# The prompt passes the layer first, and its expert rows are gathered and used between the blocks of the sample's projection

## The chip, the cores and the metric

The program runs on the 8 cores of one Trainium2 chip, one copy on each core, with nothing exchanged between them. The metric is the device time of the slowest core. The inputs are the same as those of the reference; each core writes its own share of the tokens.

## What is computed

One encoder layer is applied to two batches with the same weights: a prompt of 256 tokens and a sample of 1024 tokens, 1024 features wide. Both batches go through the same steps and don't depend on one another.

```
h   = rms_norm(x, norm_mix_w)
q, k, v, z, xBC, dt = split(h @ w_in)                # w_in: 1024 x 3088 columns
att = neighbourhood_attention(q, k, v, rpb)          # 8 heads of 64, window 8 rows x 16 columns, learned bias
ssd = rms_norm((scan_forward + scan_backward + d_skip * x) * silu(z), ssd_norm_w)
      # x, B, C = silu(conv5(xBC)); step sizes softplus(dt + dt_bias)
x   = x + concat(att, ssd) @ w_out
hf  = rms_norm(x, norm_ffn_w)
qry = hf @ w_query                                   # 8 heads x 2 halves x 128
s   = qry against 128 keys per half; top 16 of each half, top 16 of the sums -> 16 experts of 16384 per head
x   = x + sum over heads and experts of gelu(hf . u[expert]) * softmax(s) * v[expert]
y   = rms_norm(x, norm_final_w)
```

All inputs are fp32. Per token 8 x 16 = 128 experts are read, each a row of 8 KB (1024 values of u, 1024 of v).

## The kernel before

**How the work is divided.** Each core owns 32 tokens of the prompt (CH_P) and 128 of the sample (CH_S). The scan and the attention need keys, values and states of other cores' tokens, and every core works them out for itself: it projects the columns of all tokens, each core's chunk with a halo of 2 tokens on either side for the convolution. That makes 288 columns for the prompt (8 chunks of 36), 1056 for the sample (8 of 132), 1344 in all (COLS).

**Stages.** The program is a row of stages; each is one block in which every engine has a stream of instructions of its own in the order in which they are written, joined by semaphores. A stage ends with a barrier over all engines (the records with L124 are the first after one). SyncE (SP) issues the transfers in the order of its stream; the gathers are issued by GpSimd (POOL). Nothing is scheduled by a planner: the order is the text's.

1. `project_in`. h of all tokens is formed and split into a high and a low part (`pi_h_hi`, `pi_h_lo`, type fp32r). Then come 25 blocks of 128 output columns, in the order of the list BLOCKS. For a block the weights (128 x 1024, 512 KB, `pi_wraw`) are split into a high part by ScalarE (L344) and a low part by VectorE (L390), and TensorE adds three products, high by high, high by low, low by high (L271), 8 steps deep, with 3 x 448 moving columns for blocks x and B, 2 x 442 for k and v, one matmul of 256 for q, z and C, of which only the core's own tokens are wanted. The sum (`pi_acc`, two buffers) is taken and scaled by VectorE (L400), and for x, B, C convolved by it (L417, L419) and put through silu by ScalarE (L350). The step sizes dt come first and are worked through in between (L292 to L301 on TensorE).
2. `attention`. Ten units, eight heads of the sample (576 keys) and two groups of the prompt (256 keys): scores and bias (L577), exponential, a turn (L594), the weighted sum (L606). SP loads the biases three units ahead, and behind them what later stages need (L563).
3. `ssd` part 1 (from L751; it loads `sd_drow` and `sd_nrow`, L774 and L775, as its first act) and part 2 (from L942): the scan of both batches.
4. `project_out_and_peer` (from L1052). The output projection (L1032), norms, queries (L1166), then ten units of 16 picks each, in the order of the list UNITS: eight of the sample, one head each for 128 tokens, and two of the prompt, four heads each for 32 tokens, so that all 128 partitions are filled. For a unit: scores (L1177, for the prompt L1182), top 16 in two halves (VectorE, L1342 to L1381), then per pick one gather of 128 rows of 8 KB (L1139), the dot product with u (L1390), gelu and gate (ScalarE, L1273 and L1276), a diagonal matrix of the weights (L1282), and two matmuls of 512 columns with it that add the weighted v to the output (`spread_pick`, L1194). A ring of 8 buffers (RING) holds the gathered rows, 4 places in `pr_rows` and 4 in the tile of `w_out`, whose name they bear in the records. So 160 gathers of 1.05 MB.

Each fp32 matmul is two records on TensorE, each fp32r matmul one.

```
UNITS = [("s", 0), ("s", 1), ("s", 2), ("s", 3), ("p", 0), ("s", 4), ("s", 5), ("s", 6), ("s", 7), ("p", 1)]
...
            for p in range(PICKS):
...
                if p >= RING:
                    pool.wait_ge(spread, p - RING + 1)
                pool.indirect_dma_start(out=rows(p), out_offset=None, in_=experts,
```

## Time and profile before

| | us |
|---|---|
| median of 3 runs (lowest, highest) | 900.37 (897.98, 905.25) |
| span of the profiled execution, slowest core (core 4) | 894.6 |
| the other seven cores, spans | 874.8 to 884.5 |

| engine, core 4 | busy us | share of the span | instructions |
|---|---|---|---|
| PE (TensorE, matmul) | 736.7 | 82% | 2713 |
| DVE (VectorE) | 498.4 | 56% | 1355 |
| ACT (ScalarE) | 251.0 | 28% | 602 |
| POOL (GpSimd) | 229.5 | 26% | 183 |

The span is shown in 40 slices of 22.4 us; each digit is a busy share in tenths, PEclk the TensorE clock that was granted, in tenths of full speed, DMA the mean busy share of the core's 16 DMA engines:

```profile
PE   5899999999898997987877787868787877667676
DVE  5889814665334344476464655556474755656454
PEclk9999989999958789989789998989888988888989
DMA  7511101223216007699999999999999999999994
```

The first ten or so slices are the projection: TensorE is busy, the DMA engines hardly. Slices 11 to 15 are attention and scan. From slice 17 on the gathers run, with the DMA engines busy all the time. The dot products with the gathered rows and the matmuls with the diagonal matrices are the largest groups of VectorE and TensorE.

### The profile page before, as it was taken

The numbers are of one execution on the slowest core, as the hardware profiler recorded it, in microseconds if no ns is written. First come the engines' busy times: TensorE is split into PE (matmuls) and PEld (weight loads), VectorE is DVE, ScalarE is ACT, GpSimd is POOL, SyncE is SP. The second block draws the span as 40 slices with busy tenths as digits, with TensorE's granted clock in tenths as the row PEclk, the third lists the DMA queues.
The fourth block names the chain that finished last, engine by engine and source line by source line (L and its number), as shares of the span: only waits on it lengthen the run. The fifth ranks groups of instructions, "written<-read, shape, count | busy, mean of one in ns | idle before, by whom it ended". The sixth has DMA issues, their size and how long they took to land.

```text
span 894.6 us, 8499 instructions; the slowest of 8 cores (874.8 to 894.6 us)
## 1 busy us (share of the span) xinstructions
PE 736.7 (82%) x2713; PEld 459.5 (51%) x2713; DVE 498.4 (56%) x1355; ACT 251.0 (28%) x602; POOL 229.5 (26%) x183
## 2 busy tenths in 40 slices
PE   5899999999898997987877787868787877667676
PEld 4789999999755574554333333423143333223211
DVE  5889814665334344476464655556474755656454
ACT  6332221122233432232213222322223231222233
POOL 3400000000000400034333434334433335334440
PEclk9999989999958789989789998989888988888989
DMA  7511101223216007699999999999999999999994
GB/s 231 177 61 48 48 23 48 71 64 119 72 41 224 25 1 239 256 310 338 305 326 335 346 341 330 342 333 342 335 334 339 338 317 336 338 336 337 341 351 191
DMA packets 35516, 207.79 MB, mean 232 GB/s; under 512 B 5104, under 2 KB 5360, under 8 KB 14736
## 3 DMA queue, kind: packets, MB, share of 16 engines
q0 software_dynamic: 23040, 167.78, 55.0%
q1 hardware_dynamic: 12432, 39.48, 13.4%
q8 instruction: 21, 0.34, 0.2%
q14 instruction: 23, 0.19, 0.1%
HBM read 206.59 MB, written 0.66 MB: 232 GB/s over the span
## 4 chain that ended last, share of the span: by engine, by line
DMA 23%; PE 17%; issue 7%; POOL 5%; ACT 4%; DVE 4%; POOLq 0%; DVEq 0%
DMA pr_rows<-in_experts,pr_idx 12%; PE y_s L1194 12%; DMA w_out<-in_experts,pr_idx 11%; DVE pr_junk L1390 3%; POOL pr_rows L1139 3%; POOL w_out L1139 2%; ACT pr_a L1276 2%; PE y_p L1032 2%; PE y_p L1194 1%; PE y_s L1032 1%; ACT pr_diag L1282 1%; PE pr_q_ps L1166 1%; ACT pr_a L1273 1%; ACT L1273 0%; PE pr_s_ps L1177 0%
## 5 line engine op out<-in xcount | busy, mean ns | idle before, releaser
L1194 PE MATMUL y_s<-w_out,pr_diag 128*128 128x512 f32 x256 | 136.5, 694 | 56.3 <-ACT pr_diag L1282 56.3
L1194 PE MATMUL y_s<-pr_rows,pr_diag 128*128 128x512 f32 x256 | 136.0, 692 | 41.3 <-ACT pr_diag L1282 41.3
L1390 DVE SCALAR_TENSOR_TENSOR pr_junk<-w_out,hf 128x1024 f32<-128x1024 f32 x80 | 97.5, 1225 | 112.5 <-DMA w_out<-in_experts,pr_idx 112.5
L1139 POOL DMA_INDIRECT pr_rows<-in_experts,pr_idx x80 | 101.2, 1265 | 215.2 <-PE y_s L1194 83.1
L1390 DVE SCALAR_TENSOR_TENSOR pr_junk<-pr_rows,hf 128x1024 f32<-128x1024 f32 x80 | 97.0, 1225 | 82.2 <-DMA pr_rows<-in_experts,pr_idx 81.6
L1139 POOL DMA_INDIRECT w_out<-in_experts,pr_idx x80 | 97.3, 1216 | 150.6 <-PE y_s L1194 102.8
L1194 PEld LDWEIGHTS y_s<-w_out,pr_diag 128*128 128x128 f32 x256 | 55.8, 224 | 129.2 <-issue 67.5
L271 PE MATMUL pi_acc<-pi_h_hi,pi_w_hi 128*128 128x448 f32 (+2 forms) x376 | 105.3, 357 | 13.4 <-ACT pi_w_hi L344 9.9
L1194 PEld LDWEIGHTS y_s<-pr_rows,pr_diag 128*128 128x128 f32 x256 | 55.2, 221 | 117.8 <-issue 67.0
L271 PE MATMUL pi_acc<-pi_h_lo,pi_w_hi 128*128 128x448 f32 (+2 forms) x376 | 104.2, 354 | 0.1
L271 PE MATMUL pi_acc<-pi_h_hi,pi_w_lo 128*128 128x448 f32 (+2 forms) x376 | 103.5, 352 | 0.0
L271 PEld LDWEIGHTS pi_acc<-pi_h_hi,pi_w_hi 128*128 128x128 f32 x376 | 72.0, 193 | 19.1 <-ACT pi_w_hi L344 9.9
L271 PEld LDWEIGHTS pi_acc<-pi_h_lo,pi_w_hi 128*128 128x128 f32 x376 | 72.4, 193 | 5.2 <-issue 0.7
L271 PEld LDWEIGHTS pi_acc<-pi_h_hi,pi_w_lo 128*128 128x128 f32 x376 | 72.1, 192 | 5.0 <-DVE pi_w_lo L390 0.5
L344 ACT ACTIVATE pi_w_hi<-pi_wraw 128x1024 fp32r<-128x1024 f32 x25 | 26.5, 1059 | 116.9 <-PE pi_acc L271 116.9
L1273 ACT ACTIVATE pr_a<-pr_dots 128x4 f32<-128x4 f32 (+2 forms) x46 | 9.3, 203 | 167.0 <-DVEq L1393 166.9
L551 POOL COPY at_vpT<-vT 128x256 f32<-128x256 f32 x4 | 1.4, 394 | 205.4 <-POOLq L124 205.4
L1244 ACT ACTIVATE pr_qT<-pr_q_ps 128x160 f32<-128x160 f32 (+2 forms) x18 | 5.2, 287 | 137.9 <-PE pr_q_ps L1166 137.9
L1194 PE MATMUL y_p<-pr_rows,pr_diag 128*32 128x512 f32 x64 | 33.1, 677 | 11.4 <-ACT pr_diag L1282 11.4
L1282 ACT ACTIVATE pr_diag<-consts,pr_a 128x128 f32<-128x128 f32 x128 | 41.1, 390 | 1.1
L1194 PE MATMUL y_p<-w_out,pr_diag 128*32 128x512 f32 x64 | 32.0, 652 | 9.7 <-ACT pr_diag L1282 9.7
L419 DVE SCALAR_TENSOR_TENSOR xcT<-pi_xp,pi_taps,xcT 128x1344 f32<-128x1344 f32 x24 | 38.9, 1619 | 0.8
(252 smaller groups left out, 859.0 us busy)
## 6 DMA issues: line engine op xcount, KB each, us to landing
pi_wraw<-in_w_in SPq DMA_DIRECT2D x25, 512.0 KB, 3.4
xcT<-in_xT SPq DMA_DIRECT2D x8, 672.0 KB, 5.5
wq_late<-in_w_query SPq DMA_DIRECT2D x10, 512.0 KB, 16.9
w_out<-in_w_out SPq DMA_DIRECT2D x8, 512.0 KB, 7.3
bias<-in_bias_s SPq DMA_DIRECT2D x8, 288.0 KB, 2.9
wq<-in_w_query SPq DMA_DIRECT2D x4, 512.0 KB, 9.4
pr_rows<-in_experts,pr_idx POOLq DMA_INDIRECT x80, 10.2
w_out<-in_experts,pr_idx POOLq DMA_INDIRECT x80, 10.1
```

The lines of the kernel that those rows point to most:

```text
L271: mm = pe.matmul(acc[:, acc_at(b), s * 512:s * 512 + tn], w[i][:, b % 2, k * P:(k + 1) * P], hT[j][:, k, t0:t0 + tn], start=(k + n == 0), ...
L344: act.activation(w[0][:, b % 2], wraw[:, b % WB], ACT.Copy).then_inc(w_hi, 1)
L419: ins = dve.scalar_tensor_tensor(out, xp[:, j:j + width], tap[j], out, ALU.mult, ALU.add)
L1032: mm = pe.matmul(y[:, h * 512:(h + 1) * 512], mixT[:, k, u * P:(u + 1) * P], w[:, k, h * 512:(h + 1) * 512], start=(k == 0), stop=(k == KD ...
L1139: pool.indirect_dma_start(out=rows(p), out_offset=None, in_=experts, in_offset=bass.IndirectOffsetOnAxis(ap=idx[:, n, j:j + 1], axis=0), b ...
L1166: mm = pe.matmul(q_ps[:, i % 2, 0:hi], wq_at(b)[:, k * P:(k + 1) * P], hT[:, k, 0:hi], start=(k == 0), stop=(k == KD - 1))
L1194: mm = pe.matmul(y[u][0:m, h * 512:(h + 1) * 512], diag[:, p % RING, 0:m], rows(p)[:, D + h * 512:D + (h + 1) * 512], start=(n == same[0] ...
L1244: act.activation(qT[:, b, lo:hi], q_ps[:, i % 2, lo:hi], ACT.Copy).then_inc(q_ready, 1)
L1273: own.link(act.activation(a[:, n, js[0]:js[-1] + 1], dots[:, n, js[0]:js[-1] + 1], ACT.Gelu))
L1276: own.add(act.activation(a[:, n, j:j + 1], a[:, n, j:j + 1], ACT.Copy, scale=gate[:, n, j:j + 1]))
L1282: act.activation(diag[:, p % RING, 0:m], eye, ACT.Copy, scale=a[:, n, j:j + 1]).then_inc(diag_ready, 1)
L1390: own.add(dve.scalar_tensor_tensor(junk[:, p % 2], rows(p)[:, 0:D], 1.0, hf[:, u], ALU.mult, ALU.mult, accum_out=dots[:, n, j:j + 1]))
```

## The change

The prompt leaves the stages above and gets stages of its own ahead of them; its two units of ten go out of `attention` and out of the retrieval. In order:

1. `project_prompt`: 24 blocks over the prompt's 288 columns, with the same three products (q, z and C now with 168 moving columns, the core's own tokens; L275). Four weight buffers and four sums instead of two. The dt columns are 16 fp32 matmuls of 32 output columns, four side by side. In the same stage the sample is normed for later: its squares (ScalarE), their sums (9 fp32 matmuls of one column for each of 8 slices, `squares_summed`), then, one slice per block from block 13 on, `normalise` and `split` on VectorE and `high_sample` on ScalarE. The sample's x is loaded twice for it.
2. `attention` for the prompt's two units; SP issues 19 loads of 512 KB in it (`w_out`, the own x, ten of the sixteen blocks of `w_query`, these into the buffers of the later gathers).
3. `ssd` for the prompt.
4. `retrieve_prompt`: output projection, 16 blocks of queries with 32 moving columns, scores and the first half of the top 16.
5. `project_sample`: 14 blocks (x, B, k, v of the sample, 3 x 352 and 2 x 298 columns), and 48 fp32 matmuls for dt, four side by side. Between them the prompt's 32 picks: gathers into a ring of 5 (`PromptPicks`), dots, weights, and `spread_pairs`, in which two picks are added by 4 fp32 matmuls, each into 32 rows of the output.
6. `attention`, `ssd` and `project_out_and_peer` for the sample alone, with 128 gathers. q, z and C of the sample's own tokens are worked out in step 1 with the prompt's.

```diff
--- before.py
+++ after.py
-OWN_MM = 256
+PROMPT_W = S_AT + WIDE_S
+SAMPLE_W = COLS - S_AT
...
-BLOCKS = [("dt", 0), ("x", 0), ("v", 0), ("x", 1), ("v", 1), ("x", 2), ("v", 2), ("x", 3), ("v", 3), ("B", 0),
-          ("z", 0), ("k", 0), ("B", 1), ("z", 1), ("k", 1), ("C", 0), ("q", 0), ("k", 2), ("C", 1), ("q", 1),
-          ("z", 2), ("q", 2), ("k", 3), ("z", 3), ("q", 3)]
+PROMPT_BLOCKS = [("x", 0), ("k", 0), ("x", 1), ("q", 0), ("x", 2), ("k", 1), ("x", 3), ("q", 1), ("B", 0),
+                 ("v", 0), ("B", 1), ("z", 0), ("C", 0), ("v", 1), ("C", 1), ("z", 1), ("k", 2), ("q", 2), ("k", 3),
+                 ("q", 3), ("v", 2), ("z", 2), ("v", 3), ("z", 3)]
+SAMPLE_BLOCKS = [("k", 0), ("x", 0), ("k", 1), ("x", 1), ("k", 2), ("x", 2), ("k", 3), ("x", 3), ("v", 0),
+                 ("B", 0), ("v", 1), ("B", 1), ("v", 2), ("v", 3)]
...
-UNITS = [("s", 0), ("s", 1), ("s", 2), ("s", 3), ("p", 0), ("s", 4), ("s", 5), ("s", 6), ("s", 7), ("p", 1)]
...
+def weave(main, *sides):
+    sides = list(sides)
+    for n in main:
+        for _ in range(n or 0):
+            while sides:
+                if next(sides[0], "end") != "end":
+                    break
+                sides.pop(0)
+    for side in sides:
+        for _ in side:
+            pass
...
+def project_prompt(nc, xT, norm_col, w_in, conv_w, conv_b, dt_bias, a_log, consts, mask_p, direction, pick_of,
...
+                sp.wait_ge(summed, b - WB + 1)
+                sp.dma_start(wraw[:, b % WB], w_in[w_block(*PROMPT_BLOCKS[b])]).then_inc(w_ins[b % WB], 16)
+                if XS <= b - 3 < KD:
+                    load_xs(b - 3)
+                if 12 <= b < 15:
+                    load_xs(b - 4)
+                if 19 <= b < 24:
+                    load_xs(b - 8)
...
+            def squares_summed(k):
+                pe.wait_ge(s_squared, k + 1)
+                if k == 0:
+                    pe.matmul(sums_s, cm[0:1, C_GT], cm[0:1, C_IDENT, 0:NT], start=True, stop=False)
+                for i in (NT - 1, *range(NT - 1)):
+                    at, n = TILES[i]
+                    mm = pe.matmul(sums_s[0:n, i:i + 1], sq_s[:, k % 2, at:at + n], cm[:, C_ONES, 0:1],
+                                   start=False, stop=(k == KD - 1 and i == NT - 2))
+                mm.then_inc(s_summed, 1)
...
+            def high_sample(k):
+                n = KD + k
+                act.wait_ge(s_normed, k + 1)
+                act.activation(hS[0][:, k], xs[:, n % XS], ACT.Copy).then_inc(s_hi, 1)
...
+            def normalise(k):
+                n = KD + k
+                dve.wait_ge(xs_in[n % XS], 16 * (n // XS + 1))
+                if k == 0:
+                    dve.wait_ge(s_rstd, 1)
+                dve.scalar_tensor_tensor(xs[:, n % XS], xs[:, n % XS], ncol[:, k:k + 1], rstd_s[:, 0:SAMPLE_W],
+                                         ALU.mult, ALU.mult).then_inc(s_normed, 1)
+            def split(k):
+                n = KD + k
+                dve.wait_ge(s_hi, k + 1)
+                dve.wait_ge(squared, KD)
+                dve.tensor_tensor(hS[1][:, k], xs[:, n % XS], hS[0][:, k].bitcast(F32), ALU.subtract).then_inc(s_split, 1)
...
+                if 0 <= b - RAW_AT - 1 < KD:
+                    split(b - RAW_AT - 1)
+                if 0 <= b - RAW_AT < KD:
+                    normalise(b - RAW_AT)
...
+class PromptPicks:
+    RING = 5
+    PICKS = 2 * TOPK
+    def __init__(self, sb, sem, io, xo):
+        self.rows = sb("pq_rows", [P, self.RING, 2 * D])
...
+def retrieve_prompt(nc, mixT, w, w_in, wq_in, xo_in, norm_ffn, w_query, keysT, cm, sel, pq):
...
+            for u in range(2):
+                for i in range(HEADS):
+                    b = u * HEADS + i
+                    pe.wait_ge(wq_in[b], 16)
+                    for k in range(KD):
+                        mm = pe.matmul(q_ps[:, u, i * CH_P:(i + 1) * CH_P], wq[:, b % WQ_P, k * P:(k + 1) * P], hT[:, k],
+                                       start=(k == 0), stop=(k == KD - 1))
+                    mm.then_inc(q_block, 1)
+                pe.wait_ge(q_ready, u + 1)
+                for j in range(4):
+                    for z in range(2):
+                        mm = pe.matmul(s_ps[32 * j:32 * j + CH_P, u, z * NKEY:(z + 1) * NKEY], qT[:, u, 2 * j + z],
+                                       keys[:, 2 * (4 * u + j) + z], start=True, stop=True)
+                mm.then_inc(scored, 1)
...
+def project_sample(nc, w_in, dt_bias, a_log, mask_s, between, experts, cm, sel, taps, bias, hS, xc, kT, vT, dt, adt, wst, grow, pq):
...
+    STEPS = [1, 1, 1, 2, 1, 2, 1, 1, 1, 2, 1, 2, 1, 0]
...
+                if p >= pq.RING:
+                    pool.wait_ge(pq.spread, 4 * ((p - pq.RING) // 2 + 1))
...
+            def spread_pairs():
+                yield
+                for r in range(PAIRS):
+                    pe.wait_ge(pq.diag_ready, 2 * r + 2)
+                    for q in range(2):
+                        at = (2 * r + q) % pq.RING
+                        for i in range(2):
+                            g = 2 * q + i
+                            pe.matmul(y_p[32 * g:32 * g + CH_P], pq.diag[:, at], pq.rows[:, at, D + i * 512:D + (i + 1) * 512],
+                                      start=(r == 0), stop=(r == PAIRS - 1)).then_inc(pq.spread, 1)
+                    yield
...
+                    for k in range(KD):
+                        mm = products(b, k)
+                        if b and k == KD // 2 - 1:
+                            yield STEPS[b - 1]
...
+            weave(blocks(), spread_pairs())
...
+            def dots():
+                pq.top.second_half(dve, picks, 0, pq.s[:, 0])
+                pq.top.gates(dve, picks, 0)
+                yield
+                for r in range(PAIRS):
+                    for p in (2 * r, 2 * r + 1):
+                        n, j = divmod(p, TOPK)
+                        dve.wait_ge(pq.row_in[p % pq.RING], 16 * (p // pq.RING + 1))
+                        u_row = pq.rows[:, p % pq.RING, 0:D]
+                        picks.add(dve.scalar_tensor_tensor(u_row, u_row, 1.0, pq.hf[:], ALU.mult, ALU.mult,
+                                                           accum_out=pq.dots[:, n, j:j + 1]))
+                    picks.wait()
...
+                kept = prompt.enter_context(ExitStack())
...
+                w_p = right(prompt, "w_out_p", [P, KD, D])
+                loads = [*((w_p[:, k], w_out[k], w_out_in[k]) for k in range(KD)), (pq.xo[:], x_own[:, 1], xo_in)]
+                loads += [(wq[:, b], w_query[b], wq_in[b]) for b in range(2 * pq.RING)]
+                attention(nc, "p", qT, kT_p, vT_p, bias_p, mixT_p, cm, loads)
+                halves = [(i * HALF_P, HALF_P) for i in range(2)]
+                ssd(nc, "p", xc_p, OWN_AT + OWN_P0, halves, cT, zT, d_row, ssd_norm, cm, dt_p, adt_p, wst_p,
+                    dirw[:, :, OTHERS_S:OTHERS], grow_p, mixT_p, lambda: ([], lambda pe: None))
+                kept.close()
+                retrieve_prompt(nc, mixT_p, w_p, w_out_in, wq_in, xo_in, norm_ffn, w_query, keysT, cm, sel, pq)
+            xc = left(parts, "xcT", [P, N_CONV, SAMPLE_W])
+            kv = ctx.enter_context(ExitStack())
+            kT, vT = left(kv, "kT", [P, 4, KV_S]), left(kv, "vT", [P, 4, KV_S])
+            project_sample(nc, w_in, dt_bias, a_log, mask_s, between, experts, cm, sel, taps, bias, hS, xc, kT, vT,
+                           dt_s, adt_s, wst_s, grow_s, pq)
```

**VectorE, the second half of project_prompt.** Before, in the middle of the projection (`pi_w_lo` the low part of a block's weights, `pi_acc` the sum on TensorE's side, `xcT` the convolution's output):

```order
L417 TENSOR_SCALAR xcT<-pi_xp,pi_taps 128x1344
L419 SCALAR_TENSOR_TENSOR xcT<-pi_xp,pi_taps,xcT 128x1344 x4
L400 TENSOR_TENSOR vT<-pi_acc,pi_rstd 128x884
L390 TENSOR_TENSOR pi_w_lo<-pi_wraw,pi_w_hi 128x1024
L400 TENSOR_TENSOR pi_xp<-pi_acc,pi_rstd 128x1344
L390 TENSOR_TENSOR pi_w_lo<-pi_wraw,pi_w_hi 128x1024
L417 TENSOR_SCALAR xcT<-pi_xp,pi_taps 128x1344
L419 SCALAR_TENSOR_TENSOR xcT<-pi_xp,pi_taps,xcT 128x1344 x4
L400 TENSOR_TENSOR vT<-pi_acc,pi_rstd 128x884
L390 TENSOR_TENSOR pi_w_lo<-pi_wraw,pi_w_hi 128x1024
```

After, from the block C 1 of `project_prompt` on (`pp_` its tiles; `ps_x` a slice of the sample's x, `hS_hi` and `hS_lo` its high and low part):

```order
L439 TENSOR_SCALAR cT<-pp_xp,taps 128x168
L441 SCALAR_TENSOR_TENSOR cT<-pp_xp,taps,cT 128x168 x4
L464 TENSOR_TENSOR hS_lo<-ps_x,hS_hi 128x1056
L457 SCALAR_TENSOR_TENSOR ps_x<-ps_x,pp_ncol,pp_rstd_s 128x1056
L425 TENSOR_TENSOR zT<-pp_acc,pp_rstd 128x168
L421 TENSOR_TENSOR pp_w_lo<-pp_wraw,pp_w_hi 128x1024
L464 TENSOR_TENSOR hS_lo<-ps_x,hS_hi 128x1056
L457 SCALAR_TENSOR_TENSOR ps_x<-ps_x,pp_ncol,pp_rstd_s 128x1056
L447 TENSOR_TENSOR kT_p<-pp_acc,pp_rstd 128x256
L421 TENSOR_TENSOR pp_w_lo<-pp_wraw,pp_w_hi 128x1024
L464 TENSOR_TENSOR hS_lo<-ps_x,hS_hi 128x1056
```

Before, the work between two splits of weights was of the block itself. After, two operations of 1056 columns on the sample stand between them, and the low part (`pp_w_lo`) is queued behind them.

**SP, from the end of the projection to the scan.** Before, in `attention` and `ssd`:

```order
L561 DMA bias<-in_bias_s 128x576 x5
L561 DMA bias<-in_bias_p 128x256 x2
L563 DMA xo<-in_x_own 128x2048
L563 DMA wq<-in_w_query 128x1024 x4
L563 DMA keys<-in_keysT 128x2048
L563 DMA iota<-in_iota 128x54
L563 DMA pick_of<-in_pick_of 128x32
L563 DMA wrow<-in_norm_final 128x1024
L517 UNCONDITIONAL_BRANCH
L772 UNCONDITIONAL_BRANCH
L774 DMA sd_drow<-in_d_row 128x512
L775 DMA sd_nrow<-in_ssd_norm 128x512
```

After, in the attention and the scan of the prompt (`pq_rows` holds the blocks of `w_query`):

```order
L569 DMA at_bias_p<-in_bias_p 128x256 x2
L571 DMA w_out_p<-in_w_out 128x1024 x8
L571 DMA xo_p<-in_x_own 128x1024
L571 DMA pq_rows<-in_w_query 128x1024 x10
L541 UNCONDITIONAL_BRANCH
L749 UNCONDITIONAL_BRANCH
L751 DMA sd_drow_p<-in_d_row 128x512
L752 DMA sd_nrow_p<-in_ssd_norm 128x512
```

Before, 16 loads stood ahead of the two rows that `ssd` needs (`sd_drow`, `sd_nrow`), and the first seven, the biases, each waited for a buffer that the sample's heads freed one by one. After, 21 loads stand ahead of them, none of which waits for a buffer, and only the prompt's two units are between.

**TensorE, inside a block of the sample's k or v.** Before, the matmuls of the projection were interrupted at one place, by the sums of the step sizes:

```order
L271 MATMUL pi_acc<-pi_h_hi,pi_w_hi 128x442 x2
L271 MATMUL pi_acc<-pi_h_lo,pi_w_hi 128x442 x2
L271 MATMUL pi_acc<-pi_h_hi,pi_w_lo 128x442 x2
L292 MATMUL dt_cum_ps<-dt_adt_btw,consts 128x56
L294 MATMUL dt_cum_ps<-adt,xcT 128x8 x7
L297 MATMUL dt_cum_ps<-adt,xcT 128x8 x4
L299 MATMUL dt_cum_ps<-adt,consts 128x8 x2
L301 MATMUL dt_cum_ps<-adt,consts 32x8 x2
L271 MATMUL pi_acc<-pi_h_hi,pi_w_hi 128x448 x3
```

After, in block 2 of `project_sample` (`ss_narrow` the sum of a k block, `ss_y_p` the prompt's output, `pq_diag` the diagonal matrices):

```order
L1247 MATMUL ss_narrow<-hS_hi,ss_w_hi 128x298 x2
L1247 MATMUL ss_narrow<-hS_lo,ss_w_hi 128x298 x2
L1247 MATMUL ss_narrow<-hS_hi,ss_w_lo 128x298 x2
L1290 MATMUL ss_y_p<-pq_rows,pq_diag 32x512 x4
L1247 MATMUL ss_narrow<-hS_hi,ss_w_hi 128x298 x2
L1247 MATMUL ss_narrow<-hS_lo,ss_w_hi 128x298 x2
L1247 MATMUL ss_narrow<-hS_hi,ss_w_lo 128x298 x2
```

Now four matmuls of 32 rows by 512 columns stand in the middle of the block, on a semaphore that ScalarE raises when the weights of two picks are ready; they stand once or twice in each of blocks 2 to 13.

## Rows read from the trace of the kernel before

**Rows 1.** The cores: span and mean granted TensorE clock.

```profile
core 4: 894.6 us, clock 0.893
core 5: 880.5 us, clock 0.919
```

**Rows 2.** Stretches: length, busy PE, PEld, DVE, ACT, POOL, granted clock, DMA share, GB/s.

```profile
46.50:238.60 192.10, 191.87 (x1040) 177.58 (x1039) 114.98 (x115) 42.44 (x41) 0.00 (x0) 0.98 0.18 60
240.00:294.80 54.80, 47.10 (x232) 30.89 (x233) 22.91 (x52) 19.05 (x47) 1.42 (x4) 0.68 0.35 119
294.80:339.50 44.70, 42.17 (x174) 29.55 (x175) 15.63 (x21) 18.04 (x29) 10.30 (x8) 0.84 0.04 12
339.50:357.30 17.80, 14.57 (x70) 8.82 (x68) 9.87 (x18) 4.30 (x12) 0.00 (x0) 0.94 0.95 291
...
402.70:882.50 479.80, 364.51 (x909) 159.45 (x908) 273.02 (x989) 126.98 (x415) 189.95 (x152) 0.88 0.98 336
...
114.00:116.00 2.00, 2.00 (x7) 1.81 (x6) 0.00 (x0) 1.87 (x4) 0.00 (x0) 0.50 0.86 260
```

**Rows 3.** TensorE in order of time, fp32r: start, us, line, tiles, columns, count.

```profile
9.95 1.49 PE L271 MATMUL pi_acc<-pi_h_hi,pi_w_hi 128*128 128x448 f32 x3 [9.95 <-ACT pi_w_hi L344]
...
120.38 0.78 PE L271 MATMUL pi_acc<-pi_h_hi,pi_w_hi 128*128 128x448 f32 x3
120.99 0.78 PE L271 MATMUL pi_acc<-pi_h_lo,pi_w_hi 128*128 128x448 f32 x3
...
236.81 0.28 PE L271 MATMUL pi_acc<-pi_h_hi,pi_w_hi 128*128 128x256 f32 x1
236.92 0.28 PE L271 MATMUL pi_acc<-pi_h_lo,pi_w_hi 128*128 128x256 f32 x1
```

**Rows 4.** TensorE in order of time, fp32, two records for each matmul.

```profile
110.40 1.69 PE L294 MATMUL dt_cum_ps<-adt,xcT 128*128 128x8 f32 x14
111.94 1.04 PE L297 MATMUL dt_cum_ps<-adt,xcT 128*128 128x8 f32 x8
112.83 0.92 PE L299 MATMUL dt_cum_ps<-adt,consts 128*128 128x8 f32 x4
113.68 0.38 PE L301 MATMUL dt_cum_ps<-adt,consts 32*32 32x8 f32 x4
...
346.11 7.13 PE L1032 MATMUL y_s<-w_out,mixT 128*128 128x512 f32 x16
...
472.71 2.34 PE L1166 MATMUL pr_q_ps<-hT,wq_late 128*128 128x160 f32 x16
...
532.43 1.88 PE L1194 MATMUL y_s<-pr_rows,pr_diag 128*128 128x512 f32 x4
534.24 0.65 PE L1182 MATMUL pr_s_ps<-keys,pr_qT 128*32 128x128 f32 x16
```

**Rows 5.** Groups by line and form: busy us, mean ns; idle before them, releaser.

```profile
L390 DVE TENSOR_TENSOR pi_w_lo<-pi_wraw,pi_w_hi 128x1024 fp32r<-128x1024 f32 x25 | 30.4, 1218 | 4.3 <-ACT pi_w_hi L344 4.0
...
L344 ACT ACTIVATE pi_w_hi<-pi_wraw 128x1024 fp32r<-128x1024 f32 x25 | 26.5, 1059 | 116.9 <-PE pi_acc L271 116.9
...
L1273 ACT ACT_TABLE_LOAD x11 | 14.1, 1283 | 0.2
```

**Rows 6.** Transfers: tiles, queue, count, KB each, median us to landing.

```profile
wq_late<-in_w_query SPq DMA_DIRECT2D x10, 512.0 KB, 16.9
w_out<-in_w_out SPq DMA_DIRECT2D x8, 512.0 KB, 7.3
...
sd_drow<-in_d_row SPq DMA_DIRECT2D x1, 256.0 KB, 3.2
...
pr_rows<-in_experts,pr_idx POOLq DMA_INDIRECT x80, 10.2
```

1724 lines of the change are left out of this document (970 added, 754 removed).

## Prediction, made before the changed kernel was run

> **What bounds the kernel now.** The list of the cores comes first: the slowest, core 4, takes 894.6 us at a clock of 0.893, its neighbour 880.5 at 0.919 [rows 1]. The median of the runs is 900.37, 5.8 us above this span; I sum against the span and add 5.8 at the end.
>
> The table of stretches then shows that no single engine bounds the kernel [rows 2]. From 46.5 to 238.6 us TensorE is busy for 191.87 of 192.1 us and the DMA engines for 0.18 of them: TensorE bounds the projection. From 402.7 to 882.5 it is the reverse: DMA share 0.98, 336 GB/s, and each engine idle a quarter of the time or more. One gather moves 1.05 MB, which at 336 GB/s is 3.12 us; 160 of them are 499 us, about the length from the first gather to the last. Between the two lie attention and scan, 240 to 357 us, where PE is "busy" but waits in short chains, with a granted clock of 0.68 and 0.84.
>
> So the change moves transfers from where they are the bound to where the engines for them idle. The saving is sure; the question is what the separate pass costs. The split matmuls themselves cost TensorE about what they did, so the cost lies in the new stages' waits and small matmuls.
>
> **What it saves.** 32 gathers fewer at 3.12 us: -100 us. Two of ten attention units, both with 256 keys, not 576: 54.8 us for ten makes 4 us each (estimate), -8, and +1.5 since the first biases are no longer loaded early. In the scan the prompt's share of 44.7 and of 17.8 us [rows 2]: -10 and -4, estimates by its share of the columns. Sum -120.5. The stretch from 240 us to the end, 654.6 now, becomes 534. The change gains only if all that stands ahead of the sample's attention ends before 360.5 us; today that is 240.
>
> **project_prompt.** An fp32r product of 448 columns takes 0.206 us (0.61 for three), one of 256 columns 0.117 [rows 3]; by a line between the two, 288 columns take 0.132. Then 6 blocks x and B of 24 products are 19 us, 8 of k and v at 256 columns 22.5. For the 10 blocks q, z, C the width is 168, and no row shows fp32r there. The bounds are the 256 row (0.117, no more than that for less work) and the fp32 row with 160 columns, two records of 0.137 for a matmul, 0.274 [rows 4]: 28 to 66 us. The squares' sums are 8 x 9 fp32 matmuls of one column, two records each at 0.110 (the small sums of rows 4, 0.110 at L294), 16 us. dt and the spreading of the norm 6 and the start 17 are estimates: today's first product begins at 9.95 us [rows 3], and x and weights land slice by slice after it. TensorE alone: 109 to 146.
>
> But from block 13 to 20 it is not TensorE that sets the pace. Per block VectorE and ScalarE pass one slice around: `normalise` 1.3, `high_sample` 1.1, then on ScalarE, behind it, the block's high part 1.06, VectorE's low part 1.22, `split` 1.25 (from the 1024-column operations, 1.06 and 1.22 [rows 5], by length). Each waits for the one before; they sum to 5.9, with semaphores 6.2 us a block, where the products take 2.8. What was hidden under 10 us of products per block today has no cover. Eight blocks are 27 us more: 134 at the lower price, and about 150 at the upper, where half the blocks are themselves 6.6 long. I take the middle, **142**, and 1.5 for the barrier.
>
> **Attention and scan of the prompt.** The attention has two units and nothing to overlap: 15 us (three units' worth). The scan begins with the rows `sd_drow` and `sd_nrow`, which today land 3.2 us after their issue [rows 6], with the queue empty. Now 19 loads of 512 KB are ahead of them, 10 MB, at 340 GB/s 29 us. That these queue is seen in the same group: `wq_late` lands after a median of 16.9 us, `w_out` after 7.3, where a free queue needs about 3. The scan waits until about 30 us after the start of attention, part 1 ends at 38, part 2 at 48, with barriers **50.5**. If the rows did not queue: 39.
>
> **retrieve_prompt.** 8 us to the first query, then 128 fp32 matmuls of 32 columns, 256 records. The rows for small fp32 matmuls give two prices: 0.110 in the run at L294, and 0.23 (0.92 for four, L299) once the clock had fallen; at 114 to 116 us the stretch shows a granted clock of 0.50, after 3.6 us of such small matmuls [rows 2, 4]. The level is 1.2 instead of 2.4 GHz. Twice 0.110 is 0.22. So 28 to 55 us for the queries and 41 to 67 for the stage. I take **54**: small matmuls have lowered the clock here, but nothing shows for how long.
>
> **project_sample.** 8 blocks of 48 products at 298 columns (0.136) 52.4, 6 blocks of 72 at 352 (0.161) 69.6: 122 us. dt: 48 fp32 matmuls of 352 columns, in four column groups. One fp32 record of 512 columns is 0.445 (7.13 for 16), and in the prompt's scores 16 records in four groups take 0.65 us together, 0.04 each, against 0.110 for a single narrow one [rows 4]: the groups run side by side. Then dt is 96 x 0.306 / 4 = 7 us, sums and turns 4. Each of 16 pairs: 8 records x 0.445 / 4 plus 0.2 to fill, 1.1 us, 17.6 in all. TensorE's work 151.
>
> Ahead of the pair stands a wait for the weights, and behind it the rest of the block: a late weight stops the projection. The weights come from VectorE's dots and ScalarE's gelu, which shares ScalarE with silu of the x and B blocks, each change of function a table load of 1.28 us [rows 5]. Two loads and the queue of high parts for six blocks, about 20 us in all (estimate). The gathers themselves land in 10.2 us [rows 6] with a ring of 5 and some 10 us between pairs; they fit. **172.5** with barrier.
>
> By the Trainium skill, page "TensorEngine Tiling (Array Packing)", section "Tiling Modes", changing the tiling mode drains TensorE. The pairs do so 32 times. In the trace L1182 (128*32) starts at 534.24, when the wide matmuls before it end at 532.43 + 1.88 = 534.31 [rows 4]: no drain is seen there. By the page the sum would be some 5 us higher (32 x 0.16, an estimate from it and the 0.28 us of one product less its 0.12).
>
> **Sum.** 142 + 1.5 + 50.5 + 54 + 172.5 = 420.5 against 240: +180.5, less 120.5, **+60**. The span becomes 954.6 us, the time **960**. With the low ends of the two stages in doubt (134 and 41): 939; with the high ones (150 and 67): 981.
>
> **The rivals.**
> - *Faster: TensorE stays fed.* With four weight buffers VectorE and ScalarE may run ahead, so that the slices hide, the rows land early, the clock stays full and the picks never wait: 110 + 1.5 + 39 + 41 + 152 = 343.5. Then -17: 884. It decides at 360.5 us for the start of the sample's attention. For it: TensorE is fed without a gap today. Against it: its blocks are 10 us long today, 2.8 in the new stage, and the three chains (slices, rows, attention) are in the order of the text.
> - *Within 1%.* Half of these waits vanish: 118 + 1.5 + 48 + 41 + 155 = 363.5, time 903.
> - *Slower still: the 32-column matmuls do not run side by side when 512 or 352 columns wide.* A pair costs 8 x 0.445 = 3.56, +39, dt 29 instead of 7, +22: 1021. For it, no row shows wide ones in groups; against it, the scores' 0.65.
> - *The saving fails*, because the gathers of the sample are then bound elsewhere: 128 gathers still need 400 us at 336 GB/s, and VectorE's 273 us of 480 would fall too. I see nothing for it; it sits in the upper range.
>
> **How the numbers follow.** A change of 1%, 9 us, is about what a measurement of this kernel can tell from none. Forecast 0.70, its own range 939 to 981. TensorE fed 0.12. Within 1% 0.08. Not side by side, or the saving fails, 0.10. The range 898 to 990 leaves out the first rival (0.12) and most of the last. Faster 0.12, same 0.08, slower 0.80.
>
> **What would show it.** The stretches of the new stages: project_prompt ends at 134 to 150 us, with PE idle on VectorE's low part (`pp_w_lo`) in its last third; L751's row lands some 30 us after the attention's start and VectorE or PE waits for it; the queries of `retrieve_prompt` run at a clock of 0.5 to 0.7; in `project_sample` PE waits before L1290 for ScalarE. The sample's attention starts near 420 us, and from there to the end there are 534. I am wrong if it starts before 360, or if the last stretch is not 120 us shorter.

## The result and the profile after

The changed kernel takes 1021.27 us (median; 1016.81 to 1023.83) where the kernel before takes 902.81 beside it: ratio 1.132, 95% interval 1.126 to 1.137. It is slower by 118 us. The forecast had slower, by 60 us, and a range that ended at 990: the side is right, the size and the range are wrong. Times of runs are medians over all executions; in some executions the cores of one die are granted a lower clock and take some per cent longer, and the ratios and their intervals leave these out.

The page of the changed kernel, its span of 1014.9 us in 40 slices (25.4 us each), against the same lines of before:

```profile
PE   5899865269979979997988747667777677876785
PEclk8676976576559989999799968997889898878778
DMA  8533354803118567883524989997999999999994
```

Slices 1 to 6 are `project_prompt`, with a clock of 0.6 to 0.9 where the projection before had 0.98; slices 10 to 12, at 0.5 to 0.6, are mostly the queries of the prompt; the gathers of the sample run from slice 24 to the end.

The same by stretches of core 4 (stretch, length, busy PE, PEld, DVE, ACT, POOL, granted clock, DMA share, GB/s), beside [rows 2]:

```profile
0.00:163.50 163.50, 129.35 (x780) 120.75 (x780) 91.90 (x149) 65.32 (x79) 0.20 (x4) 0.78 0.46 147
163.50:185.00 21.50, 7.03 (x60) 4.64 (x60) 3.88 (x13) 4.22 (x9) 0.00 (x0) 0.50 0.84 249
185.00:217.00 32.00, 17.62 (x48) 9.75 (x48) 3.91 (x8) 6.44 (x9) 2.36 (x4) 0.54 0.49 170
...
238.70:297.00 58.30, 57.16 (x288) 56.05 (x288) 5.18 (x40) 2.52 (x7) 0.00 (x0) 0.50 0.17 55
...
312.00:476.00 164.00, 149.38 (x981) 132.16 (x980) 112.28 (x255) 71.17 (x136) 31.94 (x27) 0.97 0.66 234
...
584.30:1002.00 417.70, 303.24 (x728) 140.38 (x728) 228.68 (x849) 109.06 (x348) 154.49 (x128) 0.84 0.96 322
```

Step by step, from the first matmul of each stage on that core:

| step | forecast us | measured us | difference |
|---|---|---|---|
| project_prompt, to the first matmul of the prompt's attention (165.3) | 143.5 | 165.3 | +21.8 |
| attention and scan, to the output projection (228.8) | 50.5 | 63.5 | +13.0 |
| retrieve_prompt, to the first load of project_sample (298.15) | 54 | 69.4 | +15.4 |
| project_sample, to the sample's attention (476.7) | 172.5 | 178.5 | +6.0 |
| from there to the end (1014.9) | 534 | 538.2 | +4.2 |
| span | 954.6 | 1014.9 | +60.3 |

The saving came: the last stretch is 538.2 us where it was 654.6. The new front ate it twice over: the sample's attention starts 237 us later on this core. Three of its steps were too small by 13 us or more; where the time went is read from the rows that follow, and what caused it from the experiments behind them.

**project_prompt, the clock.** TensorE in order of time, two places at either clock:

```profile
70.18 0.28 PE L275 MATMUL pp_acc<-pp_h_hi,pp_w_lo 128*128 128x168 f32 x1
70.29 0.27 PE L275 MATMUL pp_acc<-pp_h_hi,pp_w_hi 128*128 128x168 f32 x1
...
40.00 0.41 PE L275 MATMUL pp_acc<-pp_h_lo,pp_w_hi 128*128 128x168 f32 x1
40.21 0.41 PE L275 MATMUL pp_acc<-pp_h_hi,pp_w_lo 128*128 128x168 f32 x1
...
54.53 2.08 PE L314 MATMUL pp_rstd_s<-consts,ps_sq 128*32 128x1 f32 x18
...
74.09 3.77 PE L314 MATMUL pp_rstd_s<-consts,ps_sq 128*32 128x1 f32 x18
```

From start to start a product of 168 columns takes 0.11 us, the lower bound of the prediction, and at the lower level (1.2 GHz) 0.21; the sums of a slice's squares take 2.1 or 3.8 us. From 45 to 90 us TensorE is busy for every microsecond and is granted 0.65 of the clock on this core, 0.71 as the mean of the eight.

**project_prompt, the ring.** VectorE and ScalarE, one block in its last third:

```profile
131.00 1.31 DVE L457 SCALAR_TENSOR_TENSOR ps_x<-ps_x,pp_ncol,pp_rstd_s 128x1056 f32<-128x1056 f32 x1
...
132.35 1.08 ACT L376 ACTIVATE hS_hi<-ps_x 128x1056 fp32r<-128x1056 f32 x1 [3.69 <-DVE ps_x L457]
...
133.66 1.04 ACT L358 ACTIVATE pp_w_hi<-pp_wraw 128x1024 fp32r<-128x1024 f32 x1
...
134.74 1.23 DVE L421 TENSOR_TENSOR pp_w_lo<-pp_wraw,pp_w_hi 128x1024 fp32r<-128x1024 f32 x1 [2.09 <-ACT pp_w_hi L358]
...
135.88 1.25 DVE L464 TENSOR_TENSOR hS_lo<-ps_x,hS_hi 128x1056 fp32r<-128x1056 f32 x1
...
137.05 1.31 DVE L457 SCALAR_TENSOR_TENSOR ps_x<-ps_x,pp_ncol,pp_rstd_s 128x1056 f32<-128x1056 f32 x1
```

It comes round in 6.05 us here and in 5.7 in the blocks around it, each of its five steps behind the last, as forecast (6.2). What it cost TensorE is in the page, as the idle time ahead of a block's first product:

```profile
L275 PE MATMUL pp_acc<-pp_h_hi,pp_w_hi 128*128 128x168 f32 (+2 forms) x192 | 68.3, 356 | 24.6 <-DVE pp_w_lo L421 22.0
```

Of these 22.0 us 9.3 are the start of the stage and 11.9 lie behind 115 us, in the ring's blocks.

**Attention and scan.** SP and VectorE around the barrier between them:

```profile
171.08 13.43 SPq L571 DMA_DIRECT2D pq_rows<-in_w_query  x10
...
175.28 0.23 DVE L669 COPY mixT_p<-at_oT_p 128x64 f32<-128x64 f32 x1 [0.63 <-PE at_oT_p L619]
185.40 2.85 SPq L751 DMA_DIRECT2D sd_drow_p<-in_d_row  x1
...
202.47 0.68 DVE L833 TENSOR_TENSOR sd_acc_p<-sd_x_p,sd_drow_p 32x512 f32<-32x512 f32 x1 [14.44 <-DMA sd_nrow_p<-in_ssd_norm]
```

The attention's work ends at 175.5. But SP is still issuing loads, ten of them in 13.4 us, and the barrier waits for SP. Only at 185.4 are the rows asked for, and the scan's sums stand still until 202.5. All that time the DMA engines had work:

```profile
167.00:202.50 35.50, 10.82 (x70) 6.95 (x66) 3.88 (x12) 8.80 (x15) 2.36 (x4) 0.50 0.94 303
```

Busy share 0.94 and 303 GB/s in 35.5 us are 10.8 MB, which is the 19 loads, the biases and the two rows themselves.

**retrieve_prompt.** The queries, 128 records in 27.5 us twice over, 0.215 each at a clock of 0.50, the upper of the two bounds, without an exception:

```profile
238.68 27.52 PE L1113 MATMUL rp_part<-rp_hT,pq_rows 128*128 128x32 f32 x128 [0.47 <-ACT rp_hT L1128]
...
267.71 27.52 PE L1113 MATMUL rp_part<-rp_hT,pq_rows 128*128 128x32 f32 x128
```

### The profile page after: what moved, and what is told of

Its sections match the earlier page's. It is cut to its first block and busy times, and to the rows that moved or that the text cites. A ratio compares the mean times of both kernels' runs of the same rounds, so it can differ in the third digit from the quotient of the medians.

```text
span 1014.9 us, 10408 instructions; the slowest of 8 cores (995.5 to 1014.9 us)
## 1 busy us (share of the span) xinstructions
PE 773.5 (76%) x3486; PEld 531.2 (52%) x3486; DVE 504.6 (50%) x1446; ACT 304.5 (30%) x677; POOL 202.1 (20%) x173
## 5 line engine op out<-in xcount | busy, mean ns | idle before, releaser
L1577 PEld LDWEIGHTS y_s<-pr_rows,pr_diag 128*128 128x128 f32 x256 | 57.4, 231 | 137.1 <-issue 69.4
L1548 POOL DMA_INDIRECT pr_rows<-in_experts,pr_idx x64 | 77.6, 1213 | 183.3 <-PE y_s L1577 100.2
L275 PE MATMUL pp_acc<-pp_h_hi,pp_w_hi 128*128 128x168 f32 (+2 forms) x192 | 68.3, 356 | 24.6 <-DVE pp_w_lo L421 22.0
L1237 POOL DMA_INDIRECT pq_rows<-in_experts,pq_idx x32 | 37.2, 1162 | 194.5 <-PE ss_y_p L1290 111.4
L275 PE MATMUL pp_acc<-pp_h_lo,pp_w_hi 128*128 128x168 f32 (+2 forms) x192 | 65.6, 341 | 0.0
L275 PE MATMUL pp_acc<-pp_h_hi,pp_w_lo 128*128 128x168 f32 (+2 forms) x192 | 65.2, 340 | 0.0
L275 PEld LDWEIGHTS pp_acc<-pp_h_hi,pp_w_hi 128*128 128x128 f32 x192 | 47.4, 247 | 28.4 <-DVE pp_w_lo L421 23.6
L1113 PE MATMUL rp_part<-rp_hT,pq_rows 128*128 128x32 f32 x256 | 55.0, 401 | 0.5 <-ACT rp_hT L1128 0.5
L1113 PEld LDWEIGHTS rp_part<-rp_hT,pq_rows 128*128 128x128 f32 x256 | 54.8, 333 | 1.0 <-ACT rp_hT L1128 0.6
L1416 DVE SCALAR_TENSOR_TENSOR pq_rows<-pq_rows,pq_hf 128x1024 f32<-128x1024 f32 x32 | 38.6, 1222 | 33.1 <-DMA pq_rows<-in_experts,pq_idx 32.9
L275 PEld LDWEIGHTS pp_acc<-pp_h_hi,pp_w_lo 128*128 128x128 f32 x192 | 47.8, 249 | 0.0
L275 PEld LDWEIGHTS pp_acc<-pp_h_lo,pp_w_hi 128*128 128x128 f32 x192 | 47.7, 248 | 0.0
L421 DVE TENSOR_TENSOR pp_w_lo<-pp_wraw,pp_w_hi 128x1024 fp32r<-128x1024 f32 x24 | 29.3, 1224 | 22.6 <-ACT pp_w_hi L358 22.5
```

The source lines that it names most:

```text
L275: mm = pe.matmul(acc[:, b % 4, 0:width(kind)], w[i][:, b % WB, k * P:(k + 1) * P], columns_of(kind, j, k), start=(k + n == 0), stop=(k == ...
L421: dve.tensor_tensor(w[1][:, b % WB], wraw[:, b % WB], w[0][:, b % WB].bitcast(F32), ALU.subtract).then_inc(w_lo, 1)
L1113: mm = pe.matmul(q_ps[:, u, i * CH_P:(i + 1) * CH_P], wq[:, b % WQ_P, k * P:(k + 1) * P], hT[:, k], start=(k == 0), stop=(k == KD - 1))
L1237: pool.indirect_dma_start(out=pq.rows[:, p % pq.RING], out_offset=None, in_=experts, in_offset=bass.IndirectOffsetOnAxis(ap=pq.top.idx[:, ...
L1416: picks.add(dve.scalar_tensor_tensor(u_row, u_row, 1.0, pq.hf[:], ALU.mult, ALU.mult, accum_out=pq.dots[:, n, j:j + 1]))
L1577: mm = pe.matmul(y[:, i * 512:(i + 1) * 512], diag[:, p % RING], rows(p)[:, D + i * 512:D + (i + 1) * 512], start=(p == 0), stop=(p == PIC ...
```

## The experiments

Each starts from the changed kernel, except e8. The stages are compared by the median over the eight cores of each stage's first matmul: "front" is the start of the prompt's attention, "mixers" from there to the first matmul that turns the normed rows (`rp_h_ps`; attention, scan and output projection lie in it), "queries" from there to the first matmul of `project_sample`, "sample" from there to the sample's attention. The kernel before was measured beside each run on the same chip.

| run | us | before beside it | front | mixers | queries | sample |
|---|---|---|---|---|---|---|
| changed kernel | 1021.3 | 902.8 | 161.4 | 73.4 | 65.6 | 172.8 |
| e1_pool_squares | 1009.5 | 902.6 | 150.6 | 72.3 | 65.2 | 173.9 |
| e2_wide256 | 1012.1 | 902.6 | 156.9 | 73.0 | 64.3 | 176.3 |
| e3_rows_first | 1001.2 | 902.6 | 161.4 | 58.5 | 65.3 | 176.7 |
| e4_swap | 989.0 | 902.6 | 159.1 | 73.4 | 33.2 | 172.9 |
| e5_chain | 1011.3 | 901.0 | 149.1 | 71.8 | 65.5 | 174.2 |
| e6_wide420 | 1025.3 | 901.0 | 158.8 | 73.2 | 65.0 | 175.9 |
| e7_rows_early | 992.8 | 901.0 | 161.2 | 45.9 | 65.3 | 173.5 |
| e9_three | 953.3 | 897.4 | 144.8 | 48.3 | 34.1 | 173.1 |
| e10_no_picks | 989.7 | 897.4 | 160.4 | 72.1 | 65.0 | 141.1 |
| e11_five | 954.4 | 897.4 | 137.7 | 50.5 | 34.8 | 175.9 |
| e12_wide_queries | 1002.8 | 928.5 | 159.8 | 73.1 | 43.6 | 177.0 |

### What lowers the clock: e6, e1, e2, e12

e6_wide420 widens every product of `project_prompt`:

```diff
-            return {"x": S_AT, "B": S_AT, "k": KEYS_P, "v": KEYS_P}.get(kind, OWN_W)
+            return PROMPT_W
```

> Every product of project_prompt has 420 moving columns (all that are there) in place of 168, 256 or 288; the surplus is not used. Theory A (with narrow products TensorE spends its time on loading weights, and the granted clock falls because of it: 0.71 as the mean of the cores from 45 to 90 us, where TensorE is busy all the time): the clock in that stretch rises above 0.9, and although a block costs 24 x 0.193 = 4.6 us instead of 2.7 to 3.2 at the full clock, the prompt's attention starts at most 5 us later than 161, or even earlier. Rival B (the clock is lowered by the one-column matmuls between the blocks or by something outside TensorE): the clock stays at 0.65 to 0.8, the blocks take 6 to 7 us, and the attention starts 25 to 45 us later.

The stretch from 45 to 90 us on core 3, the slowest of that run; behind it the same stretch of the changed kernel, core 4:

```profile
45.00:90.00 45.00, 45.00 (x284) 43.14 (x284) 21.95 (x49) 18.18 (x23) 0.00 (x0) 0.96 0.39 138
```
```profile
45.00:90.00 45.00, 45.00 (x259) 44.41 (x260) 20.30 (x47) 15.98 (x19) 0.00 (x0) 0.65 0.37 131
```

TensorE is busy all the time in both. With 420 columns the clock is 0.96 here and 0.97 as the mean of the cores, against 0.65 and 0.71, and the front is 2.6 us shorter although each block works through 1.5 to 2.5 times the columns. The one-column matmuls between the blocks were still there (13.5 of these 45 us), so they alone do not lower the clock. Theory A holds as far as the width goes. Its reason, the time spent on loading weights, is not shown: the records of the weight loads (PEld, the second busy time) cover 43.14 and 44.41 us, nearly all of either window. Nor does the kernel gain: its ratio is 1.136 (1.127 to 1.145), the changed kernel's 1.132. `project_sample`, with 298 and 352 columns, was granted 0.97 in the changed kernel itself (the stretch from 312 us above). By the Trainium skill, page "TensorE: Matmul & The Clock Gate", section "Part 1: The HAM clock gate (the "warmup" mystery)", the gate follows how busy TensorE has been; the records call it busy in both windows from 45 to 90 us, so here the measurement decides that a busy record alone does not say which level is granted.

e1_pool_squares takes 63 of the 72 one-column matmuls out, and lets GpSimd add the slices' squares:

```diff
+                pool.tensor_tensor(sq_s[:, 0], sq_s[:, 0], sq_s[:, 1], ALU.add).then_inc(s_added, 1)
...
-                    mm = pe.matmul(sums_s[0:n, i:i + 1], sq_s[:, k % 2, at:at + n], cm[:, C_ONES, 0:1],
-                                   start=False, stop=(k == KD - 1 and i == NT - 2))
+                    mm = pe.matmul(sums_s[0:n, i:i + 1], sq_s[:, 0, at:at + n], cm[:, C_ONES, 0:1],
+                                   start=False, stop=(i == NT - 2))
```

> The sample's squares are added up over the eight slices by GpSimd, which idles in project_prompt, and TensorE sums them over the partitions once: 9 small fp32 matmuls instead of 72. Theory A (the many one-column fp32 matmuls take time themselves, 23.2 us in the changed kernel, and hold the granted clock down for the blocks between them, 0.61 to 0.83 from 30 to 105 us): the mean clock from 30 to 105 us rises above 0.9 and the prompt's attention starts 30 us or more earlier than 165.2, near 130 to 135. Rival B (the clock is low there for another reason, such as the narrow products): the clock stays near 0.65 and only the 63 matmuls' own time goes, 15 to 20 us; the attention starts at 145 to 150. Rival C (VectorE's and ScalarE's chain over the slices sets the end whatever comes before it): under 8 us. Whole kernel against the changed one: A -30 to -40, B -15 to -20, C 0 to -8 us.

The front is 10.8 us shorter, less than A and B gave and more than C, and the clock from 45 to 90 us is 0.75 as the mean of the cores, not above 0.9 as theory A of this run had it. By itself that proves little, since TensorE was no longer busy all the time (36.59 of the 45 us on core 4); it is e6 that clears the one-column matmuls. The gain is below their own time because something new waits:

```profile
60.98 2.42 POOL L277 TENSOR_TENSOR ps_sq<-ps_sq 128x1056 f32<-128x1056 f32 x1 [4.38 <-ACT ps_sq L378]
...
61.40 3.08 DVE L428 TENSOR_TENSOR pp_w_lo<-pp_wraw,pp_w_hi 128x1024 fp32r<-128x1024 f32 x1
...
64.53 0.40 PE L284 MATMUL pp_acc<-pp_h_hi,pp_w_hi 128*128 128x256 f32 x1 [2.02 <-DVE pp_w_lo L428]
```

While GpSimd adds, VectorE's low part takes 3.08 us in place of 1.22, and TensorE waits 2.0 us for it. The Trainium skill, page "GPSIMD Engine Reference", section "1. Specifications", has the two engines contend when a VectorE instruction has two inputs in SBUF; the row agrees.

e2_wide256 gives q, z and C the 256 columns of the kernel before:

```diff
-            return h[part][:, k, OWN_AT:OWN_AT + OWN_W]
+            return h[part][:, k, PROMPT_W - OWN_MM:PROMPT_W]
```

> q, z and C are projected with 256 moving columns instead of 168 (88 columns more are computed and not used, as in the kernel before). If narrow products lower the granted clock, project_prompt's clock rises from 0.78 and the prompt's attention starts 10 to 20 us earlier than 165.2 in spite of the wider products. If the columns of these blocks do not matter for the clock: 240 products at 0.130 instead of 0.112 us at the full clock, +2 to +5 us, less where the chain over the slices sets the pace.

4.5 us less in the front (5.9 on cores 4 to 7 alone, whose clock over the run, 0.84, was near the changed kernel's, where cores 0 to 3 had 0.78), for more columns. The direction is that of e6 and the clock from 45 to 90 us is 0.75, but neither theory's size came: one had 10 to 20 us less, the other 2 to 5 more. It proves little alone.

e12_wide_queries repeats the 32 tokens four times in each query matmul:

```diff
-                        mm = pe.matmul(q_ps[:, u, i * CH_P:(i + 1) * CH_P], wq[:, b % WQ_P, k * P:(k + 1) * P], hT[:, k],
+                        mm = pe.matmul(q_ps[:, u, i * CH_P:i * CH_P + P].rearrange("p (r t) -> p r t", r=4),
+                                       wq[:, b % WQ_P, k * P:(k + 1) * P], hT[:, k].unsqueeze(1).to_broadcast([P, 4, CH_P]),
```

> retrieve_prompt's query matmuls with the 32 token columns repeated four times, 128 moving columns instead of 32; the three copies are overwritten. More columns are worked through, nothing else changes. Theory (narrow operands are what lowers the granted clock, as 420 columns in place of 168 to 288 raised it in project_prompt from 0.71 to 0.97): the clock in the queries rises from 0.50, and the 256 records take 28 to 40 us instead of 55, so that four times the columns take less time; the kernel gains 15 to 27 us. Rival (the clock stays at 0.50, since these are still small fp32 matmuls): 55 to 60 us, no gain or up to 5 us lost.

The kernel before took 886 to 948 us beside this run, and the ratio, 1.130 (1.107 to 1.153), is too wide to tell a gain of 20 us from none. The stage tells it. Core 7, the slowest:

```profile
236.44 18.63 PE L1113 MATMUL rp_part<-rp_hT,pq_rows 128*128 128x128 f32 x128 [0.47 <-ACT rp_hT L1129]
...
256.24 17.36 PE L1113 MATMUL rp_part<-rp_hT,pq_rows 128*128 128x128 f32 x128
```
```profile
240.00:255.00 15.00, 15.00 (x113) 14.86 (x112) 0.00 (x0) 0.00 (x0) 0.00 (x0) 0.81 0.68 207
```

36 us where 55 were, and the clock from 240 to 255 us between 0.81 and 1.00 on the eight cores instead of 0.50. The queries' stretch is 22 us shorter. Four times the columns take two thirds of the time. With e6 this shows it for both stages: with wider moving operands alone the clock is higher, while TensorE is busy all or nearly all the time either way.

### The ring of slices: e5

```diff
                 scaled(xp[:, HALO:HALO + n], b, n, at).then_inc(taken, 1)
+                if 0 <= b - RAW_AT < KD:
+                    normalise(b - RAW_AT)
                 if WB <= b + 3 < N:
                     w_low(b + 3)
...
                 if 0 <= b - RAW_AT - 1 < KD:
                     split(b - RAW_AT - 1)
-                if 0 <= b - RAW_AT < KD:
-                    normalise(b - RAW_AT)
```

> In project_prompt, VectorE's normalise of a slice stands ahead of the low part of the weights and not behind the split, so that ScalarE's high_sample and VectorE's low part run at the same time. Theory (the ring of normalise, high_sample, high part, low part, split, 6.04 us a block measured from block to block between 131 and 137 us, sets the last third of the stage): the period falls to VectorE's own 4.2 to 4.5 us and the prompt's attention starts 10 to 16 us earlier than the 161 us that is the median over the cores. Rival (TensorE at the lower clock, 5.1 us per block of 256 columns, sets the pace there anyway): 0 to 5 us.

VectorE in order of time, core 0:

```profile
118.96 1.31 DVE L459 SCALAR_TENSOR_TENSOR ps_x<-ps_x,pp_ncol,pp_rstd_s 128x1056 f32<-128x1056 f32 x1
120.18 1.22 DVE L421 TENSOR_TENSOR pp_w_lo<-pp_wraw,pp_w_hi 128x1024 fp32r<-128x1024 f32 x1
121.32 1.25 DVE L466 TENSOR_TENSOR hS_lo<-ps_x,hS_hi 128x1056 fp32r<-128x1056 f32 x1
122.82 1.31 DVE L459 SCALAR_TENSOR_TENSOR ps_x<-ps_x,pp_ncol,pp_rstd_s 128x1056 f32<-128x1056 f32 x1
```

The ring comes round in 3.9 to 4.5 us, VectorE idle for 0.6 us at most between its steps; the front is 12.3 us shorter, and the clock from 120 to 150 us rises from 0.79 to 0.94 as the mean of the cores. The ring set the pace of the last third.

### The loads and the barrier: e3, e7

e3_rows_first moves the ten query loads:

```diff
-                attention(nc, "p", qT, kT_p, vT_p, bias_p, mixT_p, cm, loads)
+                attention(nc, "p", qT, kT_p, vT_p, bias_p, mixT_p, cm, loads[:KD + 1])
...
                 sp.dma_start(nrow[:], rows_bcast(norm_row, SSD_W)).then_inc(rows_in, 16)
+                for to, src, signal in behind:
+                    sp.dma_start(to, src).then_inc(signal, 16)
```

> The ten loads of the query weights move from the prompt's attention behind the two row loads of the prompt's scan. Theory: in the changed kernel the barrier after the attention waits for SP, which is still issuing loads until 184.5 when the last work ended at 175.5, and the scan then waits for its rows until 202.3, behind the data of 19 loads. Moved, the scan starts at about 177 and the rows land by about 188: 18 to 22 us less before the output projection. Rival (only the data in the queue matters, not SP's issuing): 10 to 13 us less. Second rival (the query weights then come late and retrieve_prompt waits for them): the gain is given back, 0 to 5 us less in all.

14.9 us less in the mixers, between the theory's 18 to 22 and the rival's 10 to 13. The scan now starts 10.6 us after the attention, not 20.4. That does not make 9.8 us the price of SP's issuing: the ten loads have left the queue ahead of the rows as well, and in the changed kernel the DMA engines were busy until the rows had landed. The run moves both at once and does not part them. And the scan still waits for its row:

```profile
174.25 0.33 SPq L751 DMA_DIRECT2D sd_drow_p<-in_d_row  x1
...
175.13 10.89 SPq L754 DMA_DIRECT2D pq_rows<-in_w_query  x10
...
190.20 0.68 DVE L835 TENSOR_TENSOR sd_acc_p<-sd_x_p,sd_drow_p 32x512 f32<-32x512 f32 x1 [13.32 <-DMA sd_nrow_p<-in_ssd_norm]
```

`sd_nrow` took 15.5 us to land, with only nine loads ahead and ten issued behind it. The last of the nine (`xo_p`) had landed at 183.2, and the row came 6.9 us later, while the loads behind it moved (1.5 to 7.6 us later on the eight cores). e7_rows_early puts the two rows ahead of everything but the biases:

```diff
-                attention(nc, "p", qT, kT_p, vT_p, bias_p, mixT_p, cm, loads)
+                rows = [(drow_p[:], rows_bcast(d_row, SSD_W), prow_in), (nrow_p[:], rows_bcast(ssd_norm, SSD_W), prow_in)]
+                attention(nc, "p", qT, kT_p, vT_p, bias_p, mixT_p, cm, rows + loads[:KD + 1])
```

> As e3_rows_first, and the two row loads stand right behind the biases in the prompt's attention, ahead of all weights, in tiles of their own. In e3 the loads that were issued behind the rows still delayed them (13.3 us of waiting for sd_nrow in spite of only nine loads ahead). Theory: the rows have landed when the scan asks for them, and another 10 to 12 us go beside the 9 of e3; the output projection starts 20 us earlier after the attention's start than in the changed kernel (63.5 to about 43). Rival (the scan is then held by another load or by its own chain): 45 of those 63.5 stay above 52.

```profile
175.02 11.29 SPq L755 DMA_DIRECT2D pq_rows<-in_w_query  x10
177.68 0.68 DVE L836 TENSOR_TENSOR sd_acc_p<-sd_x_p,drow_p 32x512 f32<-32x512 f32 x1
```

No wait for the rows is left (they landed 3.3 to 7.1 us after their issue on the eight cores), and the mixers are 27.5 us shorter than in the changed kernel. The whole kernel is at a ratio of 1.102 (1.095 to 1.109).

### The queries themselves: e4

```diff
-                        mm = pe.matmul(q_ps[:, u, i * CH_P:(i + 1) * CH_P], wq[:, b % WQ_P, k * P:(k + 1) * P], hT[:, k],
-                                       start=(k == 0), stop=(k == KD - 1))
...
+                            mm = pe.matmul(to[32 * g:32 * g + CH_P], hT[:, k], wq[:, b % WQ_P:b % WQ_P + 2, k * P:(k + 1) * P],
+                                           start=(kk == 0), stop=(kk == 1))
```

> retrieve_prompt's queries with the operands exchanged: the 32 tokens are the weights of the matmul and the query matrix moves through, 256 columns at a time in four column groups side by side, 128 records in place of 256; the four partial sums are added and turned by 16 small matmuls. Theory (the 256 records cost 55 us because each pays for 128 rows of weights, 0.215 us at the low clock, for 32 columns): the stage shrinks from 69.4 to about 30 us, the whole kernel by 35 to 42 us. Rival (the granted clock and the wait for the query weights set the stage): it shrinks by less than 20 us, with TensorE waiting for query weights.

The stretch falls from 65.6 to 33.2 us and the ratio to 1.100 (1.086 to 1.115). Core 7:

```profile
239.19 5.35 PE L1120 MATMUL rp_part<-pq_rows,rp_hT 128*32 128x256 f32 x64 [0.47 <-ACT rp_hT L1146]
...
249.96 1.93 PE L1120 MATMUL rp_y_ps<-pq_rows,rp_hT 128*32 128x256 f32 x16 [2.59 <-DMA pq_rows<-in_w_query]
```

Now TensorE waits a little for the last query weights, as the rival said, but only for 4.1 us in all.

### The two terms measured alone: e8, e10

> The kernel before without the retrieval of the prompt: its two units of 16 picks each, their scores and top 16 are left out, so the prompt's output lacks the experts' part; everything else stays. It measures the saving alone. By 3.12 us for a gather 32 fewer are 100 us: 795 to 805 us. If the sample's units are then bound by something else (VectorE's dots or the matmuls with the diagonal matrices), less is saved, 60 to 80 us.

```diff
-UNITS = [("s", 0), ("s", 1), ("s", 2), ("s", 3), ("p", 0), ("s", 4), ("s", 5), ("s", 6), ("s", 7), ("p", 1)]
+UNITS = [("s", 0), ("s", 1), ("s", 2), ("s", 3), ("s", 4), ("s", 5), ("s", 6), ("s", 7)]
```

799.66 us against 901.02, ratio 0.885 (0.878 to 0.893): 101 us for 32 gathers and what belongs to them, 3.17 each. The saving was priced rightly.

> The changed kernel with 2 of the prompt's 32 picks in project_sample; 30 gathers, their dots, weights and matmuls are left out, so the prompt's output lacks most of the experts' part. It measures what the picks cost where they now stand. project_sample takes 173 us as a median over the cores. By the sum of the prediction (16 pairs of 1.1 us and 20 us of waits) it falls by 30 to 37 us, to about 138; if the picks only fill idle time of TensorE it falls by less than 15; if their transfers and ScalarE's work also slow the weights down, by more than 45.

```diff
-    PAIRS = pq.PICKS // 2
+    PAIRS = 1
```

`project_sample` is 31.7 us shorter without 30 of the 32 picks. The prediction had 37.6 for all. So the picks cost about a third of the 101 us that they save.

### Together: e9 and e11

> The three changes that each took a named wait away, together: e5_chain, e7_rows_early, e4_swap. If the three waits lie one behind the other and nothing else takes their place, they add: medians over the cores 12 + 28 + 32 us, the sample's attention starts at 473 - 72 = 401, the whole kernel near 945 to 955, still 5% above the kernel before. Rival (a wait removed in one stage is met again in the next, for instance the second half of the query weights or the first weights of project_sample): less than 55 us in all, above 965.

The sample's attention starts at 400.3 us, forecast 401, and the kernel takes 953.3 us against 897.4: the three gains add (16.6, 25.1 and 31.5 us by the table), and the kernel is still 56 us slower than before.

> e9_three with e1_pool_squares and e2_wide256 added. Alone they moved the start of the prompt's attention by 11 and 5 us (medians over the cores), through fewer small matmuls and a somewhat higher clock. If they add to the chain's 12 us: the prompt's attention at 133 to 137, the kernel at 930 to 940. If VectorE is now what sets project_prompt (with GpSimd working beside it in e1 it was busy 14.7 of 15 us from 60 to 75), they add little: attention at 143 to 148, the kernel within 6 us of e9_three.

The front falls to 137.7, near the 133 to 137 of the forecast, but the mixers and the sample's projection are 2 to 3 us longer, and the kernel stays at 954.4 us (ratio 1.067, 1.061 to 1.074) where 930 to 940 were forecast. No version beat the kernel before. Left open is what else would have to go from the 400 us ahead of the sample's attention to come under 360. The widening of e6 and e12 was not tried together with the other changes.

## Why the prediction was wrong

- **What bounds it, and the saving: right.** 101 us for the gathers alone (e8); the stretch behind the front became 538.2 us, forecast 534.
- **project_prompt, +21.8: the step that failed is its price for TensorE.** "one of 256 columns 0.117 [rows 3]; by a line between the two, 288 columns take 0.132", and the squares "two records each at 0.110", were taken from a stretch with a granted clock of 0.98, whose other blocks had 442 and 448 columns. I did weigh the lower clock for the queries and nowhere else. In the new stage the clock was 0.71 in a stretch where TensorE never pauses, and it is the narrower operands that lower it (e6: 0.97 with 420 columns). PE was busy 129 us where the sum at the low price had 92 (109 less the 17 of the start): the products took 100.2 against 69.5, the squares' sums 22.6 against 16. Another 7.9 us it waited at two places of the sample's norm (`ps_sq`, `ps_spread`), which the sum did not have.
- **The ring of slices: right in its place and period** (5.7 to 6.05 against 6.2), and e5 gave 12.3 us back, limited by VectorE's own 4.2. What it adds to TensorE's own work was over-sized: 25 to 27 us in the sum, 11.9 in the trace, since the slower products filled more of each period.
- **A slip in the sum.** Eight blocks at 6.2 instead of 2.8 us are 27 more than 109, so 136, not 134; at the upper price only the four blocks that are not themselves 6.6 long wait, 14 more than 146, so 160, not 150. The middle would have been 148, the time 966, and the sum with both high ends 991 instead of 981. The stage took 163.8 without its barrier, above either.
- **The width 168: the low bound held.** 0.11 us, like 256 columns. The middle value added some 8 us for the wrong reason and so hid part of the miss.
- **Attention and scan, +13.0: "The scan waits until about 30 us after the start of attention" was mis-sized.** It was 37.2. The sum had 10 MB at 340 GB/s from the first moment; it was 10.8 MB at 303, beginning 1.7 us late. Taking ten loads out of the way gives 14.9 us (e3), putting the rows first another 12.6 (e7). How much SP's issuing, which held the barrier for 9 us after the work had ended, would cost without the queue of data is not shown. The other 5.8 us lie behind the wait: 26.3 us to the output projection against 20.5, at a clock of 0.69; their cause was not looked for.
- **retrieve_prompt, +15.4: a value between two bounds where the upper one held.** "small matmuls have lowered the clock here, but nothing shows for how long": they lowered it for all 55 us, and e12 shows that the width did it. The stage also took 10 us to its first query, not 8.
- **project_sample, +6.0: near.** The 16 pairs kept TensorE busy for 17.7 us, the 1.1 each of the sum, and cost 13.7 us of waiting for the weights where the sum had 20; the first loads of the stage made TensorE wait 6.0 us, which the sum did not have. The change from products to pairs and back costs something too, which the sum did not have. The pairs stand in 12 places, so there are 24 changes, and around a pair for which nothing waits the rows are:

```profile
344.69 0.65 PE L1247 MATMUL ss_wide<-hS_lo,ss_w_hi 128*128 128x352 f32 x3
345.18 0.65 PE L1247 MATMUL ss_wide<-hS_hi,ss_w_lo 128*128 128x352 f32 x3
345.75 1.06 PE L1290 MATMUL ss_y_p<-pq_rows,pq_diag 128*32 128x512 f32 x8
346.75 0.75 PE L1247 MATMUL ss_wide<-hS_hi,ss_w_hi 128*128 128x352 f32 x3
347.33 0.65 PE L1247 MATMUL ss_wide<-hS_lo,ss_w_hi 128*128 128x352 f32 x3
```

Three products take 0.49 us from start to start, the three ahead of the pair 0.57 and the first three behind it 0.58: some 0.09 at each change, about 2 us in all (estimate), where the prediction's separate estimate for such changes had 5. The waits of the pairs:

```profile
L1290 PE MATMUL ss_y_p<-pq_rows,pq_diag 128*32 128x512 f32 x128 | 17.7, 632 | 13.8 <-ACT pq_diag L1356 13.7
```

- **The rivals.** "The 32-column matmuls do not run side by side" gave 1021, the time measured, and is false all the same: the row above shows 16 pairs at 1.1 us, not 3.56. Its number is met by chance. The fast rival fell with the clock: even with the three waits gone (e9) the sample's attention starts at 400, not before 360.5.
- **The range** broke because `project_prompt` and `retrieve_prompt` (69.4 against 67) went past the upper ends given to them, the first by 14 us, and because the other stages had no upper end at all. Two of the three misses share one cause, the clock under narrow operands, so they came together.

## What to carry to other kernels

A duration read at the full clock holds only where that clock is granted: when a pass is cut into narrow operands, price each stage at either level and expect the stages to miss together. Work that is moved beside other engines' idle time brings a front of its own. Here the sample's attention starts some 235 us later, to save 116 behind it; whether the second pass could share blocks with the first is the question to ask first, and was not tried here. And loads issued in a stage hold its barrier while SP issues them and delay small rows that are asked for behind them (15.5 us for `sd_nrow` in e3). Rows issued ahead of the large loads landed after 3.3 to 7.1 us (e7), so the small and early-needed ones go first.

## What the runs showed of the hardware

- The granted clock depended on the width of the moving operand while TensorE was busy throughout: 0.71 with 168 to 288 columns, 0.97 with 420 (e6); in the queries 0.50 with 32, and 0.81 to 1.00 with 128 (e12), where on core 7 four times the columns took 36 us instead of 55.
- A transfer can still be under way while transfers issued after it move: 256 KB of `sd_nrow` landed 15.5 us after its issue and 6.9 us after the last load ahead of it, with ten loads of 512 KB issued behind it (e3); in the kernel before it landed after 3.6.
- SP needed 13.4 us to issue ten loads of 512 KB into a filled queue, where eight took 4.4 us just before (L571); the DMA engines were busy for 0.94 of the stretch from 167 to 202.5 us.
- A VectorE subtraction of 1024 columns took 3.08 us instead of 1.22 beside a GpSimd addition (e1).
- Four fp32 matmuls of 512 columns in four column groups took 1.0 us together between the wide products of `project_sample`; each change between the two kinds cost some 0.09 us more (rows at 345.75).
